# The sum of squares of seven RMS norms: eight ones-matmuls, or GpSimd adds and one

## The chip, the core and the metric

One core of a Trainium2 chip runs the whole program. The metric is the device time in microseconds of one execution, the median of several runs.

## What is computed

Two layers of a hybrid encoder work on 288 tokens (256 of a prompt, 32 of a sample) with 1024 features. Each layer does a mixer, a cross-attention and a feed-forward part (dense in layer 0, eight experts with two chosen in layer 1), each behind an RMS norm; a seventh norm stands at the end. The norm is what matters here:

```python
def rms_norm(x, g):
    xf = x.astype(jnp.float32)
    y = xf * lax.rsqrt(jnp.mean(xf * xf, axis=-1, keepdims=True) + EPS)
    return (y * g.astype(jnp.float32)).astype(x.dtype)

for l in range(DEPTH):
    h = rms_norm(x, W['norm_mix'][l])
    ...
    x = x + jnp.concatenate([o_gla, o_hg, o_rg], axis=-1) @ W['w_out'][l]
    h = rms_norm(x, W['norm_xattn'][l])
    x = x + mem_attend(h, mem_k[l], mem_v[l], W['xa_wq'][l], W['xa_wo'][l])
    h = rms_norm(x, W['norm_ffn'][l])
    ...
y = rms_norm(x, W['norm_final'])
```

## The kernel before

The residual stream lies feature-major in `xT`: 8 tiles (`KD`) of 128 features on the partitions by 288 tokens. The sum of squares over features is thus a sum over 8 tiles and over 128 partitions. Every engine has its instructions written out in its own block, and semaphores tie the blocks together; each engine works strictly in the order in which its block was written.

The norms are numbered 0 to 6: 0, 1, 2 in layer 0 (before the mixer, the attention, the feed-forward part), 3, 4, 5 in layer 1, and 6 at the end. Each one goes over three engines:

- VectorE adds a matmul result to `xT`, tile by tile (`add_residual`, L1444; before norm 6 it is `add_y`, L1842). At norm 0 `xT` is the transposed input.
- ScalarE (`norm`, L1092) squares each tile into `sq[:, d, :]` and counts `squares_ready`. At norms 1, 2 and 4 it also splits a weight unit into a high part (`unit_hi`) between squares and after the last one. Then it waits for `ssq_ready`, takes Ln and Exp of the sum into `rstd` (L1099, L1100), with a table load before each of the two.
- TensorE (`sum_squares`, L653) multiplies a 128x128 matrix of ones by each of the 8 tiles of squares and accumulates into bank 7 of PSUM: each partition then holds the sum over all features.
- VectorE (`norm`, L1455) scales `xT` by gain and `rstd` into `hT`, and TensorE's next projection takes the tiles of `hT` one at a time as they come (`normed`, or `h_split` where the tiles are split in two parts).

```python
            def sum_squares(i):
                for k in range(KD):
                    pe.wait_ge(squares_ready, KD * i + k + 1)
                    last = mm(ps[:, 7, 0:T], ones[:, :], sq[:, k, :], k == 0, k == KD - 1)
                last.then_inc(ssq_ready, 1)
```

`mm` and ScalarE's `f` are helpers, so all matmuls stand under L588 and all activations under L1079 in the profile; the names of the tiles tell them apart.

GpSimd (block from L505) clears constants, starts small DMAs (`router`, `wa2`, `wri`, `s_init`, L530 to L548), clears `a_full` and the first state of `s_all` (L551, L552) once the dense part before it is done, stores keys, values and states (L556 to L567), loads the attention cache (L560, L561), and makes two constants for the experts (L570, L572). TensorE and VectorE wait for the small loads through `layer_in`, for the clears through `work_zeroed`.

Most of the time is spent behind norm 5, in the eight experts (`expert`), on split fp32 matmuls.

Of the kernel before, what the change touches and what calls it, by code (L numbers as in the profile page):

```python
# [11 lines left out]
ALU = mybir.AluOpType  # L12
# [6 lines left out]
KD = D // P  # L19
TP, TS = 256, 32  # L20
T = TP + TS
TILES = [(0, 128), (128, 128), (256, 32)]
LAYERS = 2
# [88 lines left out]
def layer_program(nc, x_prompt, x_sample, state_gla, state_hgrn, state_rglru, state_conv, cache_mem_k, cache_mem_v,  # L112
# [7 lines left out]
    with ExitStack() as ctx:  # L120
# [8 lines left out]
        def sem(name):  # L129
            return ctx.enter_context(nc.semaphore(name))  # L130
# [21 lines left out]
        ones = sb("ones", [P, P])  # L152
# [13 lines left out]
        sq = sb("sq", [P, KD, T])  # L166
        more_rounds = sb("more_rounds", [1, 1], I32)
        ps = ctx.enter_context(nc.psum_tensor("ps", [P, 8, 512], F32))
# [113 lines left out]
        resid_done = sem("resid_done")  # L282
        squares_ready = sem("squares_ready")
        ssq_ready = sem("ssq_ready")
        rstd_ready = sem("rstd_ready")
        normed = sem("normed")
        memg_ready = sem("memg_ready")
# [217 lines left out]
        @block.gpsimd  # L505
        def _(pool):
            n_step = [0]

            def link(ins):
                n_step[0] += 1  # L510
                ins.then_inc(pool_step, 1)
                pool.wait_ge(pool_step, n_step[0])


            link(pool.memset(ones[:, :], 1.0))
            link(pool.memset(ident[:, :], 0.0))
            link(pool.affine_select(out=ident[:, :], in_=ident[:, :], compare_op=ALU.not_equal, fill=1.0, base=0,
                                    pattern=[[-1, P]], channel_multiplier=1))
            pool.sem_inc(const_ok, 1)
            link(pool.memset(restart[:, :], 1.0))  # L520
            link(pool.memset(restart[:, :].rearrange("p (c t) -> p c t", t=CH)[:, :, 0:1], 0.0))
            link(pool.iota(iota_e[:, :, :], [[0, 3], [1, NE]], base=-NE, channel_multiplier=0,
                           allow_small_or_imprecise_dtypes=True))
            link(pool.iota(view(low, 0, CH).bitcast(I32), [[0, CH]], base=0, channel_multiplier=1))
            link(pool.iota(view(low, 64, CH).bitcast(I32), [[1, CH]], base=0, channel_multiplier=0))
            link(pool.memset(wa2[:, :, :], 0.0))
            link(pool.memset(wri[:, :, :, :], 0.0))
            link(pool.memset(s_init[:, :, :], 0.0))
            pool.sem_inc(const_ok, 1)
            pool.dma_start(router[:, :, :], moe_router[0].rearrange(by_feature, p=P)).then_inc(layer_in, 16)  # L530
            for l in range(LAYERS):
                for h in range(4):
                    pool.dma_start(wa2[:, l, 64 * h:64 * h + DK_G],
                                   gla_wa2[l][:, DK_G * h:DK_G * (h + 1)]).then_inc(layer_in, 16)
            for l in range(LAYERS):
                if l:
                    pool.wait_ge(ri_ready, l)
                    pool.wait_ge(o_ready, 8 * l)
                    pool.wait_ge(kv_taken, 9 * l)
                    pool.wait_ge(chunk_ready, CHUNK_NO["wo", 8 * l - 1] + 1)  # L540
                for i, w in enumerate((rg_wr, rg_wi)):
                    for blk in range(4):
                        r0 = 64 * (blk % 2)
                        pool.dma_start(wri[r0:r0 + 64, i, blk // 2, r0:r0 + 64], w[l, blk]).then_inc(layer_in, 16)
                for h in range(4):
                    r0 = 64 * (h % 2)
                    pool.dma_start(s_init[r0:r0 + DK_G, h // 2, :], state_gla[l, 0, h]).then_inc(layer_in, 16)
                    pool.dma_start(s_init[r0:r0 + DK_H, 2 + h // 2, :], state_hgrn[l, 0, h]).then_inc(layer_in, 16)  # L548

                pool.wait_ge(chunk_ready, CHUNK_NO[("dn", 7) if l else ("mem", 3)] + 1)  # L550
                link(pool.memset(a_full[:, :, :, :, :], 0.0))  # L551
                link(pool.memset(s_all[:, 0, :, :], 0.0))  # L552
                pool.sem_inc(work_zeroed, 1)

                pool.wait_ge(act_emptied, emptied("kv", 16 * l + 15))
                pool.dma_start(mem_k_p[l, 0].rearrange("(t p) h d -> p t (h d)", p=P), kp[:, :, :]).then_inc(kv_stored, 16)  # L556
                pool.dma_start(mem_v_p[l, 0].rearrange("(t p) h d -> p t (h d)", p=P), vp[:, :, :]).then_inc(kv_stored, 16)

                pool.wait_ge(o_ready, 8 * (l + 1))
                pool.dma_start(ks[:, :, :], cache_mem_k[l, 0].rearrange("(t p) h d -> p t (h d)", p=P)).then_inc(cache_in, 16)  # L560
                pool.dma_start(vs[:, :, :], cache_mem_v[l, 0].rearrange("(t p) h d -> p t (h d)", p=P)).then_inc(cache_in, 16)  # L561
                pool.wait_ge(kv_taken, 9 * (l + 1))
                for g, (go, ho) in enumerate(((gla_p, hgrn_p), (gla_s, hgrn_s))):
                    for h in range(4):
                        r0 = 64 * (h % 2)
                        pool.dma_start(go[l, 0, h], s_fin[r0:r0 + DK_G, g, h // 2, :]).then_inc(stored, 16)
                        pool.dma_start(ho[l, 0, h], s_fin[r0:r0 + DK_H, g, 2 + h // 2, :]).then_inc(stored, 16)  # L567

            pool.wait_ge(chunk_ready, DENSE_LAST)
            link(pool.affine_select(out=tri[:, :], in_=ones[:, :], compare_op=ALU.is_gt, fill=0.0, base=0,  # L570
                                    pattern=[[1, P]], channel_multiplier=-1))
            link(pool.iota(iota_c[:, :], [[1, C]], base=0, channel_multiplier=0, allow_small_or_imprecise_dtypes=True))  # L572
            pool.sem_inc(const_ok, 1)
            pool.wait_ge(small_ready, 1)
            for (dst, a, n, pat) in ((rglru_p, 0, 4, "l b (k p) -> (l b k) p"), (rglru_s, 4, 4, "l b (k p) -> (l b k) p"),
                                     (conv_p, 8, 12, "l b j (k p) -> (l b j k) p"),
                                     (conv_s, 20, 12, "l b j (k p) -> (l b j k) p")):
                pool.dma_start(dst.rearrange(pat, p=P), stage3[a:a + n, :]).then_inc(stored, 16)
            pool.wait_ge(stored, 16 * (16 * LAYERS + 4))
            pool.wait_ge(kv_stored, 16 * 2 * LAYERS)  # L580
# [3 lines left out]
        def _(pe):  # L584
            state = {"c": 0, "u": 0, "m": 0}

            def mm(out, lhsT, rhs, first, last):
                return nc.tensor.matmul(out, lhsT, rhs, start=first, stop=last)  # L588
# [62 lines left out]
                close_bank(last)  # L651

            def sum_squares(i):  # L653
                for k in range(KD):
                    pe.wait_ge(squares_ready, KD * i + k + 1)
                    last = mm(ps[:, 7, 0:T], ones[:, :], sq[:, k, :], k == 0, k == KD - 1)
                last.then_inc(ssq_ready, 1)


            pe.wait_ge(const_ok, 1)  # L660
# [1 line left out]
            for t, (t0, rows) in enumerate(TILES):  # L662
                for g in range(2):
                    b = open_bank("x")
                    for j in range(4):
                        d = 4 * g + j
                        last = nc.tensor.transpose(ps[:, b, P * j:P * j + rows], xtok[0:rows, t, P * d:P * d + P],
                                                   ident[0:rows, 0:rows])
# [37 lines left out]
            for l in range(LAYERS):  # L706
# [15 lines left out]
                if l == 0:  # L722
                    pe.wait_ge(mem_normed, 1)
                    for t in range(2):
                        for g in range(2):
                            b = open_bank("mem")
                            for j in range(4):
                                d = 4 * g + j
                                last = nc.tensor.transpose(ps[:, b, P * j:P * j + P], mtok[:, t, P * d:P * d + P], ident[:, :])
# [4 lines left out]
                for i in range(2):  # L734
                    for j in range(2):
                        last = mm(ps[:, 4 + 2 * i + j, 0:T], wri[:, i, j, :], u_t[:, j, :], True, True)
# [22 lines left out]
                for j in range(2):  # L759
                    last = mm(ps[:, 4 + j, 0:T], wa2[:, l, P * j:P * j + P], gaT[0:RANK, :], True, True)  # L760
# [23 lines left out]
                for t, (t0, rows) in enumerate(TILES):  # L784
                    b = open_bank("kdt")
                    for pr in range(PAIRS):
                        last = nc.tensor.transpose(ps[0:rows, b, P * pr:P * pr + P], kl_t[:, pr, t0:t0 + rows],
                                                   ident[:, :])
# [5 lines left out]
                for c in range(NCH):  # L794
# [3 lines left out]
                    for h in range(HEADS):  # L798
                        p0, pr = 64 * (h % 2), h // 2
                        last = mm(ps[p0:p0 + 64, 4 + c % 4, DV * pr:DV * pr + DV],  # L800
                                  kd_tok[r0:r0 + CH, tile, P * pr + p0:P * pr + p0 + 64],
                                  v_tok[r0:r0 + CH, tile, DV * h:DV * h + DV], True, True)
# [8 lines left out]
                for g in range(2):  # L811
# [6 lines left out]
                    for c in range(NCH):  # L818
                        for h in range(4 * g, 4 * g + 4):
                            p0, pr = 64 * (h % 2), h // 2  # L820
                            s = s_all[p0:p0 + 64, c, pr, :] if c < 8 else s_init[p0:p0 + 64, pr, :]
                            last = mm(ps[0:DV, 4 + h % 4, CH * c:CH * c + CH], s, ql_t[p0:p0 + 64, pr, CH * c:CH * c + CH],
                                      False, c == NCH - 1)
# [8 lines left out]
                for d in range(KD):  # L832
# [6 lines left out]
                    for j in range(2):  # L839
                        last = mm(ps[:, b, 0:T], w[:, 8 + j, :], la[:, j, :], False, j == 1)  # L840
# [7 lines left out]
                for g in range(2):  # L848
                    if g:
                        pe.wait_ge(cache_in, 32 * (l + 1))  # L850
                    for t in range(2):
                        for q4 in range(2):
                            b = open_bank("kt")
                            for j in range(4):
                                d = 4 * q4 + j
                                last = nc.tensor.transpose(ps[:, b, P * j:P * j + P],
                                                           (ks if g else kp)[:, t, P * d:P * d + P], ident[:, :])
# [1088 lines left out]
```

## Time and profile before

| what | value |
|---|---|
| median of 3 runs | 1905.65 us |
| the three runs | 1905.27, 1905.65, 1912.62 us |
| profiled execution, span | 1912.8 us (no time other than its span is given for it) |
| TensorE matmul busy | 1806.8 us (94%) |
| TensorE weight load busy | 1596.7 us (83%) |
| VectorE busy | 1125.3 us (59%) |
| ScalarE busy | 951.0 us (50%) |
| GpSimd busy | 56.0 us (3%) |
| granted TensorE clock, mean | 0.957 of full speed |

The profiled execution is at the level of the slowest of the three runs. Matmul records overlap, so the busy time of TensorE says that it is rarely idle, not that it runs at its peak. In a time line a row is a run of like instructions: start, length, engine and line, then the instruction, its shapes, how many, and in brackets how long the engine had been idle before and what ended that.

### The profile page before, as it was taken

Reading aid. Unit: us, or ns where it says so; the run is one execution under the profiler, and the core shown is the slowest. Engines: PE = TensorE matmul, PEld = TensorE weight load, DVE = VectorE, ACT = ScalarE, POOL = GpSimd, SP = SyncE. Lnnn points to the kernel's source line nnn. Section 1 sums busy time; section 2 is a strip of 40 time slices with the busy share of each in tenths; the row PEclk is TensorE's granted clock in tenths of the full one; section 3 lists DMA queues with packets and bytes.
Section 4 is the critical chain, followed back from the end, with each engine's and each line's share of the span. In section 5 each row is a group of like instructions: output and inputs, shape, how many; then the busy total and the mean of one; then the engine's idle time right before and its main releaser. Section 6 shows DMA issues by size and latency. Waiting matters only on the chain.

```text
span 1912.8 us, 32747 instructions
## 1 busy us (share of the span) xinstructions
PE 1806.8 (94%) x13637; PEld 1596.7 (83%) x13637; DVE 1125.3 (59%) x1272; ACT 951.0 (50%) x1089; POOL 56.0 (3%) x106
## 2 busy tenths in 40 slices
PE   7999998899999999999898999999999999999995
PEld 5778877789998787968687889898898889898984
DVE  5156214344443245413437878797887878787884
ACT  2344424353433143433335767665775767666672
POOL 3000100010000000020000000000000000000000
PEclk9999789899999999979888999999999999999998
DMA  8124343145557323424185989999897989899760
GB/s 195 50 90 133 132 119 110 44 128 166 162 151 178 84 84 119 152 88 131 45 264 186 365 276 366 303 333 346 279 365 259 365 275 366 290 332 364 261 224 26
DMA packets 350357, 392.23 MB, mean 205 GB/s; under 512 B 24653, under 2 KB 324841, under 8 KB 350265
## 3 DMA queue, kind: packets, MB, share of 16 engines
q1 hardware_dynamic: 345328, 381.05, 61.0%
q0 software_dynamic: 4640, 9.76, 1.4%
q8 instruction: 72, 1.18, 0.3%
q14 instruction: 21, 0.16, 0.0%
q10 hardware_dynamic: 296, 0.07, 0.0%
HBM read 384.78 MB, written 6.08 MB: 204 GB/s over the span
## 4 chain that ended last, share of the span: by engine, by line
PE 88%; ACT 5%; DVE 4%; DMA 1%; issue 1%; POOL 0%; DVEq 0%; ACTq 0%; SPq 0%
PE ps L588 86%; ACT ring L1079 1%; ACT L1079 1%; DVE w_lo L1854 1%; PE ps L1003 1%; ACT w_hi L1079 1%; ACT kvw_hi L1079 1%; DVE dw_lo L1437 1%; DMA ring<-in_xa_wq_dram 1%; DVE ring L1717 1%; ACT dw_hi L1079 0%; ACT low L1079 0%; PE ps L1053 0%; DMA ring<-in_ffd_w_dram 0%; DVE hT L1455 0%
## 5 line engine op out<-in xcount | busy, mean ns | idle before, releaser
L1854 DVE TENSOR_TENSOR w_lo<-ring,w_hi 128x2048 fp32r<-128x2048 f32 x264 | 603.5, 2291 | 86.6 <-ACT w_hi L1079 79.2
L1079 ACT ACTIVATE w_hi<-ring 128x2048 fp32r<-128x2048 f32 x264 | 504.9, 1913 | 140.6 <-PE ps L588 139.9
L588 PE MATMUL ps<-w_hi,hg_hi 128*96 128x256 f32 x1408 | 399.1, 283 | 2.1 <-DVE hg_lo L1831 2.1
L588 PE MATMUL ps<-w_hi,hg_lo 128*96 128x256 f32 x1408 | 395.0, 281 | 0.0
L588 PE MATMUL ps<-w_lo,hg_hi 128*96 128x256 f32 x1408 | 394.5, 280 | 0.0
L588 PEld LDWEIGHTS ps<-w_hi,hg_hi 128*96 128x96 f32 x1408 | 228.7, 162 | 8.7 <-issue 2.3
L588 PEld LDWEIGHTS ps<-w_lo,hg_hi 128*96 128x96 f32 x1408 | 228.1, 162 | 5.7
L588 PEld LDWEIGHTS ps<-w_hi,hg_lo 128*96 128x96 f32 x1408 | 229.3, 163 | 0.0
L1437 DVE TENSOR_TENSOR dw_lo<-ring,dw_hi 128x2048 fp32r<-128x2048 f32 (+1 forms) x54 | 113.1, 2094 | 156.6 <-ACT dw_hi L1079 156.6
L588 PE MATMUL ps<-h_hi,dw_hi 128*128 128x288 f32 x608 | 184.7, 304 | 12.7 <-DVE h_lo L1450 12.5
L1079 ACT ACTIVATE low<-ps 96x256 f32<-96x256 f32 (+5 forms) x192 | 75.1, 398 | 226.6 <-PE ps L588 215.9
L588 PE MATMUL ps<-h_lo,dw_hi 128*128 128x288 f32 x608 | 182.1, 300 | 0.0
L588 PE MATMUL ps<-h_hi,dw_lo 128*128 128x288 f32 x608 | 181.4, 298 | 0.0
L588 PE MATMUL ps<-hT,ring 128*96 128x288 f32 (+2 forms) x544 | 137.9, 414 | 6.0 <-DVE hT L1455 6.0
L588 PE MATMUL ps<-w_hi,a_hi 128*96 128x512 f32 x352 | 142.5, 405 | 0.0
L588 PE MATMUL ps<-w_hi,a_lo 128*96 128x512 f32 x352 | 138.6, 394 | 0.0
L588 PE MATMUL ps<-w_lo,a_hi 128*96 128x512 f32 x352 | 138.0, 392 | 0.0
L1079 ACT ACTIVATE dw_hi<-ring 128x2048 fp32r<-128x2048 f32 (+1 forms) x54 | 94.6, 1752 | 83.5 <-PE ps L588 45.7
L588 PEld LDWEIGHTS ps<-hT,ring 128*96 128x96 f32 (+2 forms) x544 | 94.4, 175 | 46.3 <-issue 8.6
L588 PEld LDWEIGHTS ps<-h_hi,dw_hi 128*128 128x128 f32 x608 | 116.0, 191 | 15.4 <-issue 13.7
L588 PEld LDWEIGHTS ps<-h_hi,dw_lo 128*128 128x128 f32 x608 | 117.2, 193 | 0.0
L588 PEld LDWEIGHTS ps<-h_lo,dw_hi 128*128 128x128 f32 x608 | 117.0, 192 | 0.0
(263 smaller groups left out, 2571.9 us busy)
## 6 DMA issues: line engine op xcount, KB each, us to landing
ring<-in_moe_w_dram SPq DMA_DIRECT2D x264, 1024.0 KB, 5.8
ring<-in_ffd_w_dram SPq DMA_DIRECT2D x22, 1024.0 KB, 5.3
ring<-in_ffd_w_dram SPq DMA_DIRECT2D x16, 704.0 KB, 4.6
ring<-in_w_in_dram SPq DMA_DIRECT2D x14, 768.0 KB, 4.6
ring<-in_w_in_dram SPq DMA_DIRECT2D x8, 1024.0 KB, 5.5
ring<-in_xa_wk_dram SPq DMA_DIRECT2D x8, 1024.0 KB, 5.4
ring<-in_xa_wv_dram SPq DMA_DIRECT2D x8, 1024.0 KB, 5.2
ring<-in_xa_wq_dram SPq DMA_DIRECT2D x8, 1024.0 KB, 5.1
```

What stands on the lines that cost most here:

```text
L588: return nc.tensor.matmul(out, lhsT, rhs, start=first, stop=last)
L1003: last_ = nc.tensor.transpose(ps[:, 4, C * j:C * j + C], a_tok[0:C, s % 2, P * j:P * j + P], ident[0:C, 0:C])
L1079: return nc.scalar.activation(out, in_, func, **kw)
L1437: V.tensor_tensor(view(dw_lo, (n % DSLOTS) * SLOT, unit_words(n)), slot(n, unit_words(n)), view(hi_place(n, m), 0, unit_words(n)).bitcast( ...
L1717: V.tensor_copy((kts if g else ktp)[:, 4 * q4:4 * q4 + 4, P * t:P * t + P], ps[:, b, :].rearrange("p (j m) -> p j m", m=P)).then_inc(dve_e ...
L1854: V.tensor_tensor(view(w_lo, off, SLOT), view(ring, moe_slot(u) * SLOT, SLOT), view(w_hi, off, SLOT).bitcast(F32), ALU.subtract).then_inc( ...
```

## The change

GpSimd adds tiles 1 to 7 of the squares onto tile 0, one after another, and TensorE does one ones-matmul on tile 0. A new semaphore, `sq_summed`, counts the adds. In GpSimd's block the seven adds of norm 0 stand ahead of the first DMA starts; those of norms 1 and 2 (and 4 and 5) at the end of a layer's pass; those of norm 3 after the loads of `wri` and `s_init` for layer 1 and ahead of the clear of `a_full`; those of norm 6 after the two constants.

```diff
+        sq_summed = sem("sq_summed")
...
+            def sum_tiles(i):
+
+                for k in range(1, KD):
+                    pool.wait_ge(squares_ready, KD * i + k + 1)
+                    if k > 1:
+                        pool.wait_ge(sq_summed, (KD - 1) * i + k - 1)
+                    pool.tensor_tensor(sq[:, 0, :], sq[:, 0, :], sq[:, k, :], ALU.add).then_inc(sq_summed, 1)
+
             link(pool.memset(ones[:, :], 1.0))
...
             pool.sem_inc(const_ok, 1)
+            sum_tiles(0)
             pool.dma_start(router[:, :, :], moe_router[0].rearrange(by_feature, p=P)).then_inc(layer_in, 16)
...
+                if l:
+                    sum_tiles(3 * l)
                 pool.wait_ge(chunk_ready, CHUNK_NO[("dn", 7) if l else ("mem", 3)] + 1)
                 link(pool.memset(a_full[:, :, :, :, :], 0.0))
...
                         pool.dma_start(ho[l, 0, h], s_fin[r0:r0 + DK_H, g, 2 + h // 2, :]).then_inc(stored, 16)
+                sum_tiles(3 * l + 1)
+                sum_tiles(3 * l + 2)
 
             pool.wait_ge(chunk_ready, DENSE_LAST)
...
             pool.sem_inc(const_ok, 1)
+            sum_tiles(3 * LAYERS)
             pool.wait_ge(small_ready, 1)
...
             def sum_squares(i):
-                for k in range(KD):
-                    pe.wait_ge(squares_ready, KD * i + k + 1)
-                    last = mm(ps[:, 7, 0:T], ones[:, :], sq[:, k, :], k == 0, k == KD - 1)
-                last.then_inc(ssq_ready, 1)
+                pe.wait_ge(sq_summed, (KD - 1) * (i + 1))
+                mm(ps[:, 7, 0:T], ones[:, :], sq[:, 0, :], True, True).then_inc(ssq_ready, 1)
```

GpSimd's instructions at the start of the program, before (`wa` and `wri` are weights of the mixer; the lists show what an instruction waits for):

```order
L527 MEMSET wri 128x512 [waits pool_step]
L528 MEMSET s_init 128x384 [waits pool_step]
L530 DMA router<-in_moe_router_dram 128x8x8 [waits pool_step]
L533 DMA wa<-in_gla_wa_dram 16x48 x8
L544 DMA wri<-in_rg_wr_dram 64x64 x4
L544 DMA wri<-in_rg_wi_dram 64x64 x4
```

And with the change (its lines are numbered in the changed file):

```order
L536 MEMSET wri 128x512 [waits pool_step]
L537 MEMSET s_init 128x384 [waits pool_step]
L522 TENSOR_TENSOR sq<-sq 128x288 [waits pool_step,squares_ready]
L522 TENSOR_TENSOR sq<-sq 128x288 [waits sq_summed,squares_ready] x6
L540 DMA router<-in_moe_router_dram 128x8x8
L543 DMA wa<-in_gla_wa_dram 16x48 x8
L554 DMA wri<-in_rg_wr_dram 64x64 x4
```

All DMA starts of that place now stand behind seven adds that wait for ScalarE's squares.

TensorE at norm 3, between the last matmul of the dense part and the first projection of layer 1, before:

```order
L588 MATMUL ps<-ff_lo,dw_hi_58 128x288
L588 MATMUL ps<-ff_hi,dw_lo 128x288
L588 MATMUL ps<-sq,ones 128x288 [waits squares_ready] x8
L588 MATMUL ps<-hT,ring 128x288 [waits normed,dve_emptied,unit_in2]
L588 MATMUL ps<-hT,ring 128x288 [waits normed] x7
```

And with the change:

```order
L603 MATMUL ps<-ff_lo,dw_hi_58 128x288
L603 MATMUL ps<-ff_hi,dw_lo 128x288
L603 MATMUL ps<-sq,ones 128x288 [waits sq_summed]
L603 MATMUL ps<-hT,ring 128x288 [waits normed,dve_emptied,unit_in2]
L603 MATMUL ps<-hT,ring 128x288 [waits normed] x7
```

Seven of the eight matmuls are gone, and the one that is left waits for GpSimd and no longer for ScalarE; nothing else moved on TensorE.

## Rows read from the trace of the kernel before

**Rows 1.** The page's first line.
```profile
span 1912.8 us, 32747 instructions
```

**Rows 2.** View of tile sq: times of one in ns (min/median/max); waiters in us, times.
```profile
L588 PE MATMUL ps<-sq,ones x112: 405/406/849, 12.6 to 1888.9; 128*128 128x288 f32 x112
...
  ACT rstd L1079: 9.3, 4
```

**Rows 3.** Time line of ScalarE at norm 1: start us, us, instruction.
```profile
286.61 0.81 ACT L1079 ACTIVATE sq<-xT 128x288 f32<-128x288 f32 x2 [2.72 <-DVE xT L1444]
...
290.58 0.50 ACT L1079 ACTIVATE rstd<-ps,epsc 128x288 f32<-128x288 f32 x1
```

**Rows 4.** Time lines of ScalarE and TensorE at norm 3, ScalarE's at norm 5.
```profile
614.42 0.44 ACT L1079 ACTIVATE sq<-xT 128x288 f32<-128x288 f32 x1 [5.35 <-DVE xT L1444]
...
617.81 0.50 ACT L1079 ACTIVATE rstd<-ps,epsc 128x288 f32<-128x288 f32 x1 [1.65 <-PE ps L588]
...
613.73 4.04 PE L588 MATMUL ps<-sq,ones 128*128 128x288 f32 x16
620.76 2.42 PE L588 MATMUL ps<-hT,ring 128*128 128x288 f32 x9 [2.99 <-DVE hT L1455]
...
984.07 0.44 ACT L1079 ACTIVATE sq<-xT 128x288 f32<-128x288 f32 x1 [2.75 <-DVE xT L1444]
...
987.46 0.50 ACT L1079 ACTIVATE rstd<-ps,epsc 128x288 f32<-128x288 f32 x1 [1.65 <-PE ps L588]
```

**Rows 5.** Time lines of ScalarE and TensorE at norm 0.
```profile
12.11 2.77 ACT L1079 ACTIVATE sq<-xT 128x288 f32<-128x288 f32 x8 [3.06 <-DVEq L1471]
...
19.72 0.50 ACT L1079 ACTIVATE rstd<-ps,epsc 128x288 f32<-128x288 f32 x1 [3.53 <-PE ps L588]
...
12.61 7.07 PE L588 MATMUL ps<-sq,ones 128*128 128x288 f32 x16 [0.30 <-ACT sq L1079]
```

**Rows 6.** Time line of ScalarE at norm 6.
```profile
1881.72 3.84 ACT L1079 ACTIVATE sq<-xT 128x288 f32<-128x288 f32 x8 [7.83 <-DVE xT L1842]
...
1889.32 0.50 ACT L1079 ACTIVATE rstd<-ps,epsc 128x288 f32<-128x288 f32 x1 [2.46 <-PE ps L588]
```

**Rows 7.** Groups by shape on GpSimd and VectorE: busy us, mean ns | idle before.
```profile
L520 POOL MEMSET restart<- 128x288 f32 x1 | 0.3, 338 | 0.2 <-POOL ident L517 0.2
L570 POOL TENSOR_SCALAR_AFFINE_SELECT low<-ones 128x128 f32<-128x128 f32 x1 | 0.3, 293 | 147.1 <-PE ps L588 147.1
L515 POOL MEMSET ones<- 128x128 f32 x1 | 0.2, 204 | 0.3 <-POOLq L1935 0.3
...
L1450 DVE TENSOR_TENSOR h_lo<-hT,h_hi 128x288 fp32r<-128x288 f32 x24 | 10.8, 451 | 0.7
```

**Rows 8.** Time line of GpSimd: last small load, last state store, the two clears.
```profile
18.07 0.57 POOL L548 DMA_DIRECT2D s_init<-in_state_hgrn_dram  x1
...
242.43 0.55 POOL L567 DMA_DIRECT2D out_dram<-s_fin  x1
...
613.95 2.66 POOL L551 MEMSET ring<- 128x3072 f32 x1 [214.48 <-PE ps L588]
616.67 0.42 POOL L552 MEMSET ring<- 128x384 f32 x1
```

**Rows 9.** Time lines: first reader of wri (TensorE), first of the cleared state (VectorE).
```profile
67.03 2.11 PE L588 MATMUL ps<-ring,wri 128*128 128x288 f32 x8
...
766.51 0.55 DVE L1688 TENSOR_TENSOR ring<-ring 128x384 f32<-128x384 f32 x1
```

**Rows 10.** Windows behind norms 0, 1, 2, 3: length; busy PE, PEld, DVE, ACT, POOL; PEclk, DMA, GB/s.
```profile
22.70:30.00 7.30, 7.30 (x18) 5.32 (x19) 6.50 (x28) 0.45 (x3) 0.00 (x0) 0.58 1.52 165
294.40:300.40 6.00, 5.71 (x25) 4.87 (x26) 5.20 (x13) 2.67 (x6) 0.00 (x0) 0.72 0.00 0
398.00:406.00 8.00, 7.33 (x35) 7.08 (x36) 5.70 (x14) 4.83 (x10) 1.47 (x3) 0.61 0.07 14
620.70:626.00 5.30, 5.24 (x22) 4.16 (x23) 3.01 (x9) 0.47 (x2) 0.00 (x0) 1.00 1.32 236
```

## The prediction

> **What bounds the kernel now.** I read the page's head first, then the view of the tile of squares, then the time lines of ScalarE, TensorE and GpSimd around each norm, and last the windows with the granted clock. The profiled execution spans 1912.8 us [rows 1]; all sums below are made against it.
>
> The tile view prices what is removed. One ones-matmul in fp32 leaves two records, so the 112 records of [rows 2] are 7 norms x 8 tiles x 2. A record takes 0.406 us, but they overlap: 16 of them take 4.04 us at norm 3 [rows 4], a pitch of 0.25 us. One tile thus costs TensorE 0.50 us, and the change takes 49 of 56 tiles away: 24.7 us of TensorE time. What counts is who waits for that time. The last line of [rows 2] answers it: ScalarE's Ln (the first instruction of `rstd`) waited for the sum at four of the seven norms, 9.3 us together. At the other three it waited for nothing on TensorE. So whatever the sum costs, **no more than 9.3 us can come back through that wait**, which is 0.49% of the span.
>
> The four waits are 3.53 us at norm 0 [rows 5], 1.65 us at norms 3 and 5 each [rows 4], 2.46 us at norm 6 [rows 6]. They are counted from the end of the table load that ScalarE does before the Ln, so a sum that is ready earlier than that load gains nothing more. At norm 1 (and in the same way at 2 and 4) ScalarE splits a weight unit between the last square and the load; its Ln starts at 290.58 with no wait shown [rows 3].
>
> **The new path, and its prices.** After the last square there now come one GpSimd add, one matmul, then the Ln. The hops: GpSimd's memset of 613.95 ends at 616.61 and the next starts at 616.67 [rows 8], so a step that waits for its predecessor costs 0.06 us; I take 0.06 for the hop from ScalarE and to TensorE too. The matmul is two records, 0.25 + 0.41 = 0.66 us at full clock; at half clock 0.50 + 0.85 (the longest record in [rows 2]) = 1.35 us. To the Ln it is another 0.04 us (norm 3's records end at 617.77, its Ln starts at 617.81 [rows 4]).
>
> No row shows a two-input GpSimd instruction. The nearest are these [rows 7]: a memset of the very shape 128x288, 0.338 us; a memset of 128x128, 0.204 us; an affine select that also reads 128x128, 0.293 us. Reading one input so costs 0.09 us for 128 columns, 0.20 us for 288. With two inputs I estimate 0.338 + 2 x 0.19 = **0.72 us**. The low end is the memset alone, 0.34 us; the high end is two one-input passes, 2 x 0.53 = 1.06 us. I take 0.72, as it is built on both kinds of row; a chain step is then 0.78 us.
>
> VectorE subtracts two SBUF tiles of 128x288 in 0.451 us [rows 7]. The Trainium skill ("GPSIMD Engine Reference", "Performance versus the Vector engine") speaks against the change here: a two-input add is about twice as slow on GpSimd as on VectorE. By that ratio the add would be 0.90 us, by an estimate from that page and this row, and the sum below would end at +1.4 us instead of -1.5; no run here shows it yet.
>
> **Norm by norm** (difference of the start of the Ln; the chain is serial because every add writes tile 0):
> - Norms 3 and 5: squares arrive one by one, behind residual adds, so six adds are done before the last square. Norm 3: the square ends at 614.86; + 0.06 + 0.72 + 0.06 + 0.66 + 0.04 = 616.40 against 617.81 [rows 4]: **-1.4 us**. Norm 5 has the same shape: **-1.4 us**. Bounds: -1.65 (the whole wait) and -1.07.
> - Norm 6: eight squares in 3.84 us [rows 6], one per 0.49 us, faster than 0.78. The second ends at 1882.65, so the chain of seven ends at 1882.71 + 6 x 0.78 + 0.72 = 1888.11, the Ln starts at 1888.87 against 1889.32: **-0.45 us**. Bounds -2.46 and +1.9.
> - Norm 0: squares come every 0.33 us; the second ends at 12.89 [rows 5]; chain end 12.95 + 5.40 = 18.35; the matmul at half clock (the old 16 records took 7.07 us here, so that clock was low), Ln at 19.80 against 19.72: **+0.1 us**. Bounds -2.6 and +2.5.
> - Norms 1, 2 and 4: **0**. What hides them is the weight split and table load. Tightest is norm 1, where two squares come together: the seventh ends at 287.05, two adds, hops and the matmul give 289.37, 1.2 us before the Ln. The cover is gone only from 1.32 us per add.
>
> Together -3.2 us.
>
> **The moved DMA issues.** At the start GpSimd's seven adds stand ahead of 25 DMA starts (router, 8 of `wa2`, 8 of `wri`, 8 of `s_init`), whose last one started at 18.07 [rows 8] and moves behind the chain, to about 31.5. The first reader, TensorE's product with `wri`, starts at 67.03 [rows 9]: over 35 us to spare, 0 us. In layer 1 the loads of `wri` and `s_init` wait for norm 2's adds (1 to 2 us), with hundreds of us to spare. The two clears at 613.95 to 617.09 wait for norm 3's adds until about 615.7; their first reader is at 766.51 [rows 9]: 0. The state stores are issued by 242.98 [rows 8], before the squares of norm 1 end at 287.42. SP's queue waits for chunk counts, not for the sum. VectorE is not asked for anything new.
>
> **The clock.** After the norms [rows 10] show TensorE between its two levels: mean 0.58 after norm 0, 0.72 after norm 1, 0.61 after norm 2. Read as time at 1.2 GHz, (1 - mean) x 2 x length, that is 3.4 us after norm 1 and 6.2 us after norm 2. After norm 3 it stays at 1.00, though TensorE had stood idle for 2.99 us [rows 4]. The change takes 3.5 us of matmuls out ahead of that gap and puts a wait of about 2 us there. I expect a fall at norm 3 too, the one new one. TensorE is busy 5.24 of 5.30 us behind it [rows 10], so half of such a stretch is lost: 1.7 us (bounds 0 and 3.1). At norms 0, 1 and 2 the clock falls already, and norms 4 to 6 I take to be like them: 0.
>
> The Trainium skill ("TensorE: Matmul & The Clock Gate", Part 1) says that the slow clock is the default and activity lifts it; by it the -1.4 us of norm 3 become a small loss, which is what I put in, but norm 3's own row of before, 1.00 after a gap of the same length as norm 0's, does not settle it.
>
> **Sum:** -3.2 + 1.7 = -1.5 us. On the median of the three runs, 1905.65 us, that is **1904.2 us**, no change: a measurement of this kernel tells about 0.5% (9.5 us) from nothing. The profiled execution lies 7 us above that median, at the level of the slowest run shown (1912.62).
>
> **The rivals.**
> - *The chain of adds becomes the bound (slower).* Let d be one add. The four open norms sum to 16d - 14.7 us, plus 1.7 for the clock. That reaches +9.5 us at **d = 1.4 us**; at d = 2 us it is +19, and norms 1 and 4 add 1.3 us each, 1927 us. For it: no two-input row on GpSimd, and ScalarE and VectorE work on the same memory meanwhile. Against it: 1.4 us would be four times the memset of the same shape. Chance 0.07.
> - *TensorE's 24.7 us all come back (faster),* 1881 us. It needs TensorE to be what the norm waits for, or to have other work in the gap. Against it: the 9.3 us cap [rows 2], and behind the sum its queue holds only projections that wait for the normed tiles. Chance 0.02. With lucky clock phases in the many stretches that change phase, faster by over 0.5% gets 0.04 in all.
> - *The clock does not fall at norm 3:* 1902.5 us; *it falls there for 6 us:* 1905.6. Both are no change.
> - *The change doesn't take the sum off TensorE* because GpSimd is still issuing DMAs when the squares come: the state stores are out at 242.98 [rows 8], 43 us before norm 1's last two squares [rows 3]; under 0.01.
>
> **How the numbers follow.** With all low bounds, and no clock loss, the gains are 2.6 + 2.46 + 2 x 1.65 = 8.3 us: 1897.3, hardly all at once. With all high bounds 2.5 + 1.9 - 2.1 + 3.1 = +5.4: 1911. The runs of before lie at 1905.3 to 1912.6. So 1898 to 1912. Slower gets 0.08 (long adds, 0.07, and an unforeseen stall), faster 0.04, no change 0.88.
>
> **What would show it.** In the profile after: seven single sums on TensorE (14 records), 49 GpSimd adds at 0.5 to 0.9 us; ScalarE's waits for the sum gone or under 0.4 us at norms 3 and 5 and still 2 us or more at norms 0 and 6; `wri` loaded by 37 us; a granted clock under 1 right after norm 3. Adds above 1.4 us, a wait of the Ln at norm 1, or a first `wri` product that waits for its load would prove me wrong.

## The result, and the profile after

The changed kernel takes 1914.8 us (median of 20 runs, 1911.6 to 1921.7); the kernel before, beside it, 1908.6 us (20 runs, 1904.7 to 1914.0). The ratio is **1.0027, interval 1.0017 to 1.0037: 5 us slower**, where 1.5 us faster was forecast. The two profiled executions are only 1.2 us apart (1914.0 and 1912.8 us [rows 1]), because that of before lies at the upper end of its runs; so differences are read stage by stage here, not from the spans.

The view of the tile of squares shows that the change does what it says: 14 records on TensorE in place of 112 [rows 2], 49 adds on GpSimd. The Ln's waits have not shrunk, though: 9.6 us where there were 9.3.

```profile
L522 POOL TENSOR_TENSOR sq<-sq x49: 785/793/813, 12.6 to 1888.6; 128x288 f32<-128x288 f32 x49
...
L603 PE MATMUL ps<-sq,ones x14: 405/642/849, 19.1 to 1890.2; 128*128 128x288 f32 x14
...
  ACT rstd L1092: 9.6, 4
```

ScalarE's time line after the change at norms 0, 1, 3, 5 and 6 (start, length, instruction, idle before it and who ended it) splits them:

```profile
20.44 0.50 ACT L1092 ACTIVATE rstd<-ps,epsc 128x288 f32<-128x288 f32 x1 [4.60 <-PE ps L603]
...
294.54 0.50 ACT L1092 ACTIVATE rstd<-ps,epsc 128x288 f32<-128x288 f32 x1
...
620.50 0.50 ACT L1092 ACTIVATE rstd<-ps,epsc 128x288 f32<-128x288 f32 x1 [0.83 <-PE ps L603]
...
987.47 0.50 ACT L1092 ACTIVATE rstd<-ps,epsc 128x288 f32<-128x288 f32 x1 [0.41 <-PE ps L603]
...
1890.91 0.50 ACT L1092 ACTIVATE rstd<-ps,epsc 128x288 f32<-128x288 f32 x1 [3.76 <-PE ps L603]
```

Against [rows 4 to 6] that is +1.07 us at norm 0, -0.82 and -1.24 at norms 3 and 5, +1.30 at norm 6; at norm 1 there is no wait, as before [rows 3]. **Together +0.3 us in this pair of profiles**: the gains are real, and the two places where the squares come faster than GpSimd can add them eat them. (The wait of before at norm 0, 3.53 us, turns out below to be a long one; against the others the sum is worse.) GpSimd's and TensorE's time lines at norms 0, 3 and 6 tell why:

```profile
12.63 6.39 POOL L522 TENSOR_TENSOR sq<-sq 128x288 f32<-128x288 f32 x7 [7.85 <-ACT sq L1092]
1883.03 6.40 POOL L522 TENSOR_TENSOR sq<-sq 128x288 f32<-128x288 f32 x7 [895.87 <-ACT sq L1092]
...
19.08 1.33 PE L603 MATMUL ps<-sq,ones 128*128 128x288 f32 x2 [7.11 <-POOL sq L522]
...
619.29 1.17 PE L603 MATMUL ps<-sq,ones 128*128 128x288 f32 x2 [1.89 <-POOL sq L522]
...
1889.58 1.30 PE L603 MATMUL ps<-sq,ones 128*128 128x288 f32 x2 [4.69 <-POOL sq L522]
```

Seven adds take 6.39 us, so a chain step is (6.39 - 0.79) / 6 = 0.93 us. And the one product that is left takes 1.17 and 1.30 us at norms 3 and 6 in place of 0.66; the granted clock over it is 0.58 and 0.50 there. Idle time ahead of it doesn't settle that by itself: at norm 5, after the same 1.89 us of idle, it takes 0.75 us at full clock.

By these two profiles the 5 us are elsewhere. TensorE's time line between two of the mixer's small block products (the rows of 144 records) of layer 0, far from any norm, before:

```profile
115.93 1.75 PE L588 MATMUL ps<-ring 64*32 64x32 f32 x144
117.61 8.19 PE L588 MATMUL ps<-ring,hT 128*128 128x192 f32 x48
125.73 1.75 PE L588 MATMUL ps<-ring 64*32 64x32 f32 x144
```

And after:

```profile
116.39 1.75 PE L603 MATMUL ps<-ring 64*32 64x32 f32 x144
120.49 9.84 PE L603 MATMUL ps<-ring,hT 128*128 128x192 f32 x48 [2.35 <-issue]
130.25 1.75 PE L603 MATMUL ps<-ring 64*32 64x32 f32 x144
```

The same stretch takes 13.86 us and not 9.80: **+4.06 us**. First TensorE stands still for 2.35 us with "issue", that is, waiting for nothing that the profile shows. Then the 48 products take 9.84 us in place of 8.19, and the windows behind the stall show the granted clock at 0.58:

```profile
118.20:120.50 2.30, 0.01 (x1) 0.04 (x1) 2.23 (x8) 0.79 (x1) 0.00 (x0) 1.00 0.85 283
120.50:124.60 4.10, 4.10 (x15) 4.10 (x16) 4.00 (x9) 0.00 (x0) 0.00 (x0) 0.58 0.03 10
124.60:130.00 5.40, 5.40 (x35) 4.39 (x33) 0.56 (x1) 0.66 (x2) 0.00 (x0) 1.00 0.00 0
```

No instruction that the change touches is near. What is different there is where TensorE's code lies: its stream is shorter by the seven products taken away at norm 0, 28 instructions (each product is two weight loads and two matmuls in the trace).

### The profile page after: what moved, and what is told of

The parts are those of the page before. It is cut to its first block, busy times and chain, and to the rows that moved or that the text cites. A ratio compares the mean times of both kernels' runs of the same rounds, so it can differ in the third digit from the quotient of the medians.

```text
span 1914.0 us, 32642 instructions
## 1 busy us (share of the span) xinstructions
PE 1783.4 (93%) x13539; PEld 1579.2 (83%) x13539; DVE 1125.6 (59%) x1272; ACT 950.4 (50%) x1089; POOL 94.9 (5%) x155
## 4 chain that ended last, share of the span: by engine, by line
PE 88%; ACT 5%; DVE 4%; issue 1%; POOL 1%; DMA 0%; DVEq 0%; ACTq 0%; SPq 0%; POOLq 0%
PE ps L603 86%; ACT ring L1092 1%; ACT L1092 1%; DVE w_lo L1867 1%; PE ps L1016 1%; ACT w_hi L1092 1%; ACT kvw_hi L1092 1%; POOL sq L522 1%; DVE ring L1730 1%; DVE dw_lo L1450 0%; ACT low L1092 0%; DVE hT L1468 0%; ACT rstd L1092 0%; PE ps L1066 0%; ACT dw_hi L1092 0%
```

## The experiments

Three theories: **A**, the shorter instruction stream moves the places where TensorE waits for its code; **B**, the clock falls longer around the norms; **C**, the chain of adds. The first four kernels ran on one chip, the next four on a second, the last two on a third; every ratio is to the kernel before on the same chip.

**The changed kernel again.**

> The changed kernel once more, to see what of its profile returns. Three theories for the 5 us by which it is slower. A (instruction supply): TensorE's stream is 28 instructions shorter after each norm, so the places where its next piece of code has to be loaded fall elsewhere; in the profile TensorE stands idle 2.3 us at 118 us with nothing it waits for, and the clock falls behind it, 4 us together. B (clock): TensorE idle around the norms costs longer half-speed stretches at many places. C (chain): the serial GpSimd adds at norms 0 and 6 are the loss. A expects the idle of 2 us or more at 118 us again in this profile, B and C don't need it. All expect 1.002 to 1.004 of before.

Measured 1.0023 (1.0009 to 1.0038). The stall is there again, and the stretch takes 130.07 - 116.53 = 13.54 us:

```profile
116.53 1.75 PE L603 MATMUL ps<-ring 64*32 64x32 f32 x144
120.31 9.84 PE L603 MATMUL ps<-ring,hT 128*128 128x192 f32 x48 [2.03 <-issue]
130.07 1.75 PE L603 MATMUL ps<-ring 64*32 64x32 f32 x144
```

It belongs to the program, not to one execution. What does not return is the slow product at norm 3: it takes 0.75 us this time, and the Ln waits 0.41 us there, not 0.83.

**The stream's length restored.**

```diff
             def sum_squares(i):
+                if i < 3 * LAYERS:
+                    pe.wait_ge(squares_ready, KD * i + 1)
+                    for k in range(1, KD):
+                        mm(ps[0:1, 7, 0:1], ones[0:1, 0:1], ones[0:1, 0:1], True, True)
                 pe.wait_ge(sq_summed, (KD - 1) * (i + 1))
```

> Seven one-column products of ones (1x1) ahead of the single sum at norms 0 to 5, so TensorE's stream is as long as before up to norm 6, with next to no work in it. A: no idle at 118 us, 4 us come back, ratio 1.000 to 1.001. B and C: no change against the changed kernel, 1.0027.

Measured 1.0014 (1.0000 to 1.0028). The stall is gone:

```profile
115.26 1.75 PE L603 MATMUL ps<-ring 64*32 64x32 f32 x144
116.94 8.19 PE L603 MATMUL ps<-ring,hT 128*128 128x192 f32 x48
125.05 1.75 PE L603 MATMUL ps<-ring 64*32 64x32 f32 x144
```

9.79 us, as before, from products of one column that do no work. So A holds for this stretch. The time came down by less than the 4 us: against the changed kernel on this chip by 1.7 us in the median, 2.2 in the mean (95% interval 0.2 to 4.4). This kernel is still slower than before with the stall gone, so A is not the whole of it.

**The products back as dummies.**

```diff
             def sum_squares(i):
+                for k in range(1, KD):
+                    pe.wait_ge(squares_ready, KD * i + k + 1)
+                    mm(ps[:, 7, 0:T], ones[:, :], sq[:, k, :], True, True)
                 pe.wait_ge(sq_summed, (KD - 1) * (i + 1))
```

> The seven removed products are back on TensorE as dummies (each overwritten by the single sum), GpSimd's chain stays. TensorE is as busy as before and its stream as long. A and B: 1.000 to 1.001 (the chain's waits alone, under 1 us). C: 1.0027 as the changed kernel.

Measured 1.0016 (0.9999 to 1.0032). No stall at 118 us here either. The Ln's waits are 10.5 us, as norms 3 and 5 wait for the dummies again. The ratio does not tell B from C, but the granted clock, which each run gives, says something on B. Its mean is 0.958 over 35 runs of the kernel before on this chip, 0.953 over 12 of the changed one, 0.951 with the one-column products, and 0.957 here. So with the full products gone the mean clock of the run is lower, and with them back it is restored. What that costs in time can't be read from these means, as they also count stretches in which TensorE is idle.

**No sum over tiles at all.**

```diff
             def sum_squares(i):
-                for k in range(KD):
-                    pe.wait_ge(squares_ready, KD * i + k + 1)
-                    last = mm(ps[:, 7, 0:T], ones[:, :], sq[:, k, :], k == 0, k == KD - 1)
-                last.then_inc(ssq_ready, 1)
+                pe.wait_ge(squares_ready, KD * i + KD)
+                mm(ps[:, 7, 0:T], ones[:, :], sq[:, KD - 1, :], True, True).then_inc(ssq_ready, 1)
```

> Leaves out the sum over tiles: no GpSimd adds, TensorE multiplies the last tile of squares alone, and the Ln takes a mean over 128 features in place of 1024. The waits of the Ln fall from 9.3 us to about 1 us. A: minus 8 us for the waits, plus 4 us for the idle at 118 us if the shorter stream alone makes it: 0.998. B: the clock eats most of it, 1.000 or above. C: minus 8 us, 0.996.

(The Ln's scale is set to 1.0 / P with it.) Measured 0.9983 (0.9969 to 0.9997), 3 us faster with all the Ln's waits for the sum gone: where A put it. The stall is there without any GpSimd add, so the shorter stream alone makes it:

```profile
110.83 1.75 PE L588 MATMUL ps<-ring 64*32 64x32 f32 x144
114.88 5.44 PE L588 MATMUL ps<-ring,hT 128*128 128x192 f32 x32 [2.30 <-issue]
```

**The kernel before, for a second profile.**

> The kernel before, for a second profile of it: which stretches at half speed are there in every execution, and which are luck. If the clock at norm 3 depends on the products alone (theory B), it stays at full speed there again; if it is luck of the execution, it may fall. No idle above 1.5 us is expected at 110 to 130 us (theory A).

Its span is 1906.2 us, with no stall there. The window behind norm 3 is at full clock again; but in the next kernel below, which has all its products, it is at 0.68, against 0.72 in the changed one. The rows are: the kernel before again, the next kernel, the changed one.

```profile
615.20:620.50 5.30, 5.30 (x23) 4.14 (x24) 2.83 (x9) 0.47 (x2) 0.00 (x0) 1.00 1.31 240
```

```profile
614.50:619.80 5.30, 5.30 (x15) 3.87 (x16) 2.93 (x9) 0.00 (x0) 0.00 (x0) 0.68 0.99 233
```

```profile
623.40:628.70 5.30, 5.25 (x16) 4.02 (x17) 3.00 (x9) 0.00 (x0) 0.00 (x0) 0.72 1.37 213
```

So the fall at norm 3 comes with the change, but not with it alone: of the profiles here only the two of the kernel before are at full clock there.

Norm 0 is not the same in every execution. The Ln's wait for the sum there, 3.53 us in the first profile of before [rows 5], is 2.49 us in this one and 0.61 us in the next kernel, whose norm 0 is the same:

```profile
18.32 0.50 ACT L1079 ACTIVATE rstd<-ps,epsc 128x288 f32<-128x288 f32 x1 [2.49 <-PE ps L588]
```

```profile
16.41 0.50 ACT L1081 ACTIVATE rstd<-ps,epsc 128x288 f32<-128x288 f32 x1 [0.61 <-PE ps L588]
```

The 16 records of the eight products take 7.07, 6.03 and 4.15 us in the three. The three kernels below that sum norm 0 in the old way (the split ones) wait 0.61 us too. With the chain the wait is 4.60 us in both profiles of the changed kernel. So the chain costs norm 0 between 1.1 and 4.0 us, and the +0.3 us above is the most favourable reading.

**The stall made by itself.**

```diff
             pe.wait_ge(const_ok, 1)
+            for _ in range(57):
+                mm(ps[0:1, 7, 0:1], ones[0:1, 0:1], ones[0:1, 0:1], True, True)
             pe.wait_ge(x_in, 32)
```

> The kernel before, all products and no GpSimd adds, with 57 one-column products of ones (228 instructions) put ahead of everything on TensorE, where it waits for the inputs anyway. If its code is loaded in pieces of 256 instructions, that moves every place behind it as taking 28 away does (228 = 256 - 28). A: an idle of about 2 us near 118 us and the fall of the clock behind it, +3.8 to +4.1 us between the 62nd and the 68th activation, ratio about 1.002, with nothing else changed. B and C: 1.000, no idle.

Measured 1.0011 (0.9998 to 1.0024): the time does not settle it. The profile does:

```profile
109.59 1.75 PE L588 MATMUL ps<-ring 64*32 64x32 f32 x144
113.16 8.19 PE L588 MATMUL ps<-ring,hT 128*128 128x192 f32 x48 [1.81 <-issue]
121.27 1.75 PE L588 MATMUL ps<-ring 64*32 64x32 f32 x144
```

1.81 us of stall at the forecast place, in the kernel before with nothing else touched; 11.68 us for the stretch. The clock did not fall behind it this time, so the 1.7 us of the second half are missing: the stall is certain, the fall of the clock behind it is not. That 228 instructions more act as 28 fewer fits code that is loaded in pieces of 256. The profile counts such loads: the page of the kernel before has 72 packets on the instruction queue, 16.4 KB each. The trace has the time of each. In the four profiles with this stall one of them starts 0.7 us before TensorE stops, and TensorE goes on 2.5 to 3.0 us after that start; in the kernel before the last one starts 4.9 us ahead of the 48 products. The next kernel shows the tie more plainly.

**A split of the work.**

```diff
+ADDS = {3: 6, 5: 6, 6: 3}
+SUM_AT = {6: 4}
...
-                for k in range(1, KD):
+                for k in range(1, ADDS.get(i, 0) + 1):
...
+                n = ADDS.get(i, 0)
+                order = list(range(n + 1, KD))
+                order.insert(SUM_AT.get(i, 0), 0)
+                for j, k in enumerate(order):
+                    if k or not n:
+                        pe.wait_ge(squares_ready, KD * i + k + 1)
+                    else:
+                        pe.wait_ge(sq_summed, added_before(i) + n)
+                    last = mm(ps[:, 7, 0:T], ones[:, :], sq[:, k, :], j == 0, j == len(order) - 1)
+                last.then_inc(ssq_ready, 1)
```

> A kernel from the findings: norms 0, 1, 2 and 4 as before; at norms 3 and 5 GpSimd adds tiles 0 to 6 only and TensorE takes two products (that sum, and tile 7 as soon as it is squared); at norm 6 GpSimd adds tiles 0 to 3 and TensorE takes tiles 4 to 7 and the sum last. Waits of the Ln: norms 3 and 5 from 1.65 to under 0.3 us, norm 6 from 2.46 to about 0.9; no add is behind the last square, and nothing moves ahead of norm 3. Theory A: no idle at 118 us, 4 to 5 us under before, 0.9975. B: the clock after norms 3 and 5 eats it: 1.000.

Measured **1.0101** (1.0078 to 1.0125), 19 us slower by the ratio and 16 by the medians, the worst of all, though the norms do just what was expected: the Ln at norms 3 and 5 no longer waits. Its waits on TensorE, by the waits view:

```profile
PE ps L612 <- issue: 16.5, 7, 3.2
```

Five of the seven stand in the loop over experts, 2.8 to 3.2 us each, as in this row; a sixth of 2.43 us, at the same place of another pass, is put down to VectorE by the view:

```profile
1123.82 0.52 PE L612 MATMUL ps<-w_hi,hg_hi 128*96 128x256 f32 x1 [3.13 <-issue]
```

Before, the view has 1.5 us in two stalls and the loop has none. Twelve products fewer ahead of the loop are the only change in the number of TensorE's instructions up to its end. All six stand at the first product of a pass, right behind the jump back of the loop (`pe.Fori`, seven passes); the eighth expert, written out behind the loop, has none. The pages of the two profiles tell what happens there. The instruction queue (packets, MB, share), before and in this kernel:

```profile
q8 instruction: 72, 1.18, 0.3%
```

```profile
q8 instruction: 126, 2.06, 0.4%
```

There are 54 packets more, nine for each of the six jumps back. The DMA view of 1130 to 1780 us, within the loop, has 50 of them here and none in the kernel before. So before, the passes run without loading code; here it is loaded anew in every pass. In each of the six stalls a packet starts within 0.35 us of TensorE's stop, and TensorE goes on 2.5 to 3.0 us after that start, as at 118 us: it waits for its code. Why twelve products decide whether the loop is loaded again, no run shows.

**The changed kernel, restored at norm 0 alone** (the one-column products only where i == 0).

> The changed kernel with seven one-column products at norm 0 alone: the stream is in its old place up to norm 1 and shifted from there on. A: no idle at 118 us, and none of 1 us at 750 us either (the shift of the changed kernel had none there), so under the fully padded one: 1.000 to 1.001. B and C: 1.0025.

Measured 1.0034 (1.0021 to 1.0047): a miss. The stall at 118 us is gone and the stalls on issue are 0.8 us in all, less than before; yet it is no faster than the changed kernel. The clock of its profile is the lowest of all:

```profile
core 0: 1918.2 us, clock 0.946
```

So the 5 us of the change are not the stall alone. It has the chain (C) and the lower clock (B) of the changed kernel. From the Ln of norm 3 to that of norm 4 its profile has 269.0 us at a clock of 0.93, the two of the kernel before 264.6 and 264.3 us at 0.95, and the two of the changed kernel 265.5 and 265.6 us at 0.94. So this stretch is about 4.5 us longer than before at a lower clock, which speaks for B; the Ln's wait at norm 0 (4.61 us) is the chain's. One profile does not give their shares of the time.

**The split, with the code put back.**

```diff
+PADS = {5: 12}
...
+                for j in range(PADS.get(i, 0)):
+                    if j == 0:
+                        pe.wait_ge(squares_ready, KD * i + 1)
+                    mm(ps[0:1, 7, 0:1], ones[0:1, 0:1], ones[0:1, 0:1], True, True)
```

> The split kernel, with 12 one-column products ahead of norm 5's two, so that the code behind norm 5, the loop over experts above all, lies where it lay before (6 + 6 products were taken away up to there). The split kernel lost 23 us in seven stalls of 2 to 3 us in that loop, in which TensorE waits for nothing shown. A: the seven stalls go, the waits of the Ln stay short (-1.6, -1.6, -1.5 us against before), ratio 0.997 to 0.998. If the stalls have another cause than where the code lies, they stay and the ratio stays at 1.010.

Measured **0.9978** (0.9964 to 0.9991). All six stalls of the loop are gone (six, 17.7 us together, where the expectation counted seven), and its page has 72 packets on the instruction queue again, none of them between 1130 and 1780 us. The waits view has

```profile
PE ps L613 <- issue: 1.2, 2, 0.6
```

Twelve products of one column are worth 1.2% of the run, by the two ratios to before. That is the clearest evidence for A.

**The same, put back at norm 3 and at norm 5** (`PADS = {3: 6, 5: 6}`).

> As split_pad, but 6 one-column products at norm 3 and 6 at norm 5, so that the code between the two norms lies as before as well. A: the loop is free of stalls, and the stall of 1.0 us near 745 us that the kernel before has in layer 1 is back; ratio 0.9975 to 0.9985, about 1 us above split_pad.

Measured **0.9977** (0.9960 to 0.9994), 4 us under the kernel before: not to be told from the one above it, so the 1 us that was expected between them is not seen. Its Ln at norms 3 and 6:

```profile
610.25 0.50 ACT L1114 ACTIVATE rstd<-ps,epsc 128x288 f32<-128x288 f32 x1
...
1879.29 0.50 ACT L1114 ACTIVATE rstd<-ps,epsc 128x288 f32<-128x288 f32 x1 [1.01 <-PE ps L613]
```

The Ln's gains are -1.65, -1.65 and -1.45 us, 4.7 together, about what the ratio gives. These two kernels are faster than the kernel before by a margin clear of noise, and so faster than the changed one.

## Why the prediction was wrong

The sum was -1.5 us, the measured +5. The median, 1914.8 us, is also above the range; the measured ratio on 1905.65, the base of the forecast, would be 1910.8 and inside it. The median of before had been drawn from three runs and rose by 3 us with twenty. Two steps failed: the chain at norms 0 and 6 was priced too low, and a shorter code of TensorE was taken to cost nothing.

- **What bounds it, the 9.3 us cap:** right. No more came back, and TensorE's 24.7 us went nowhere.
- **The price of an add, 0.72 us:** 0.793 measured, a tenth more, inside the bounds. The rule of the Trainium skill ("GPSIMD Engine Reference", "Performance versus the Vector engine"), twice VectorE's time, gave 0.90 and was a little high: 0.793 / 0.451 = 1.76.
- **The hop between adds, 0.06 us:** the first term that was mis-sized. It was read between two clears that wait once; an add waits for its square and for the add before it, and the step is 0.93 - 0.79 = 0.14 us longer than the add. Six steps make norm 0 +1.07 in place of +0.1, and that is against the 3.53 us of one profile; with 2.49 and 0.61 us in others of the same norm 0 it is +2.1 to +4.0.
- **The product that is left, 0.66 us at norms 3, 5 and 6:** near at norm 5 (0.75 us), and at norm 3 in the second profile (0.75). At norm 6 in both profiles, and at norm 3 in the first, it ran at the lower level (1.30 and 1.17 us), which the section on the clock had considered for the projections behind and not for the product itself. With the hop it turns norm 6 from -0.45 to +1.30.
- **Norms 1, 2 and 4 hidden, the moved DMAs free:** right; the Ln shows no wait there, and the first `wri` product starts 0.46 us later than before, no more.
- **The clock at norm 3, 1.7 us:** it fell, as forecast (0.72), but it also falls in the shifted kernel, which keeps its products (0.68). Norms 0, 1, 2 and 4 to 6 were put at nothing for the clock; over whole runs its mean fell from 0.958 to 0.953, and what that costs was not measured by itself.
- **Left out altogether:** what TensorE's own code does when it gets shorter. The text named every queue that an instruction is moved past, and took the removal of 49 products as free. It moved the code behind, and a stall of 2.0 to 2.35 us appeared 100 us later, with a fall of the clock behind it in both profiles of the changed kernel: 3.7 to 4.1 us there. Restoring the stream gave back 2.2 us in the mean (0.2 to 4.4). The rival that ended slower (adds of 1.4 us) was the wrong price, as the add takes 0.793; its place, the chain as the bound, was right at norms 0 and 6. The "unforeseen stall" in its chance of slower named no mechanism.

In the first pair of profiles the parts seem to add up: +0.3 (waits of the Ln) + 4.1 (the stretch at 118 us) leaves 1 us for the clock. But the +0.3 rests on the longest wait at norm 0, and the three kernels with all seven adds and no stall at 118 us are still 3 to 6 us slower than before. The runs show all three, the stall, the chain at norms 0 and 6, and the lower clock; how the 5 us divide among them stays open.

## What to carry to other kernels

Taking work off an engine pays only what someone waits for: read the waits on the result first, and add only what arrives before the last piece (six adds over tiles 0 to 6 here, with tile 7 going straight to TensorE). A serial chain on a second engine needs its whole step, add and waits, to be shorter than the pace at which the pieces come. And when instructions are added or removed ahead of a dense stretch or a loop on TensorE, look in the new profile for idle time on "issue" (and, with a loop, for more packets on the instruction queue) before explaining the time by the change: a few idle products that put the code back can tell the two apart, and here were worth more than the change.

## What the runs showed of the hardware

- TensorE can stand still for 2 to 3 us with no wait that the views name, at places set by how many instructions lie ahead: 2.35, 2.03, 2.30 and 1.81 us at one place in four profiles, none there in the profiles with the old length. In the loop over experts six stalls, 17.7 us together, came and went with twelve products of one column. With them came 54 packets on the instruction queue (126 against 72): the loop's code was loaded anew in every pass. In all ten stalls TensorE went on 2.5 to 3.0 us after such a packet had started.
- Behind such a stall the granted clock may fall (0.58 over 4.1 us in the changed kernel) or not (1.00 in the shifted kernel and in the one without the sum).
- A two-input fp32 add of 128x288 takes 0.793 us on GpSimd, and 0.93 us from one to the next in a chain with two waits.
- After the same 1.89 us of idle one product took 0.75 us at full clock (norm 5) and 1.17 us at 0.58 (norm 3).
- Runs of the kernel before on one chip spread by 0.75% (1903.3 to 1917.7 us), and profiles of it differ in which stretches have the lower clock.
